# Token-major chunks with a 65th normaliser column in the last mixer of a two-layer hybrid step

**Profile.** One profiled execution on the slowest core, in us unless ns is written; L12 is line 12 of the kernel. 1 busy time (PEld: TensorE's weight loads), 2 busy tenths in 40 slices (PEclk: granted clock), 3 DMA queues, 4 the chain that ended last, 5 costly groups with the idle time before them and its releaser, 6 DMA issues.

```text
span 3005.0 us, 43935 instructions
## 1 busy us (share of the span) xinstructions
PE 2848.2 (95%) x18088; PEld 2510.0 (84%) x18088; DVE 1359.4 (45%) x2323; ACT 1118.0 (37%) x1732; POOL 1453.1 (48%) x912
## 2 busy tenths in 40 slices
PE   7998988899989999999999999999999999999998
PEld 6878766677767798889988887878889779999998
DVE  6637246556725545534442366554652433222222
ACT  5442334452342544343332344443333243322232
POOL 3336333446623744446653564434763365555553
PEclk9999999999989999999999999999999999999999
DMA  4322222332222332222221242322322134223232
GB/s 164 113 78 75 81 64 78 100 110 81 83 87 73 113 126 83 87 71 85 85 78 63 72 148 85 99 72 92 97 79 86 51 97 152 92 92 92 92 92 85
DMA packets 85717, 274.34 MB, mean 91 GB/s; under 512 B 9482, under 2 KB 10762, under 8 KB 85520
## 3 DMA queue, kind: packets, MB, share of 16 engines
q1 hardware_dynamic: 71312, 243.23, 26.0%
q10 hardware_dynamic: 14208, 28.31, 2.7%
HBM read 251.31 MB, written 20.19 MB: 90 GB/s over the span
## 4 chain that ended last, share of the span: by engine, by line
PE 77%; DVE 8%; POOL 4%; ACT 3%; issue 2%; DMA 1%; ACTq 0%; DVEq 0%; POOLq 0%; SPq 0%
PE pj L631 22%; PE pj L633 22%; PE pj L632 22%; DVE sl L1632 2%; PE pm L715 2%; POOL w_lo L1521 2%; PE pm L885 1%; ACT w_hi L1041 1%; POOL m_lo L1605 1%; PE pm L981 1%; PE pm L959 1%; PE pm L989 1%; DMA out_y<-res 1%; DVE wide L2063 1%; DVE sl L2177 0%
## 5 line engine op out<-in xcount | busy, mean ns | idle before, releaser
L1521 POOL TENSOR_TENSOR w_lo<-w_raw,w_hi 128x1024 fp32r<-128x1024 f32 x428 | 1051.7, 2461 | 995.4 <-ACT w_hi L1041 995.2
L631 PE MATMUL pj<-m_hi,w_hi 128*128 128x260 f32 (+1 forms) x2320 | 747.6, 322 | 15.4 <-POOL m_lo L1605 5.9
L633 PE MATMUL pj<-m_hi,w_lo 128*128 128x260 f32 (+1 forms) x2320 | 732.1, 316 | 0.0
L632 PE MATMUL pj<-m_lo,w_hi 128*128 128x260 f32 (+1 forms) x2320 | 731.6, 315 | 0.0
L631 PE MATMUL pj<-hid,w_hi 128*128 128x260 f32 (+1 forms) x1920 | 631.6, 329 | 23.9 <-POOL hid L1598 9.8
L633 PE MATMUL pj<-hid,w_lo 128*128 128x260 f32 (+1 forms) x1920 | 621.2, 324 | 0.0
L1041 ACT ACTIVATE w_hi<-w_raw 128x1024 fp32r<-128x1024 f32 x428 | 447.8, 1051 | 390.3 <-PE pj L633 364.1
L632 PE MATMUL pj<-hid,w_hi 128*128 128x260 f32 (+1 forms) x1536 | 497.1, 324 | 0.0
L631 PEld LDWEIGHTS pj<-m_hi,w_hi 128*128 128x128 f32 x2320 | 441.8, 190 | 54.6 <-POOL w_lo L1521 10.5
L632 PEld LDWEIGHTS pj<-m_lo,w_hi 128*128 128x128 f32 x2320 | 441.3, 190 | 31.4 <-issue 3.6
L633 PEld LDWEIGHTS pj<-m_hi,w_lo 128*128 128x128 f32 x2320 | 441.6, 190 | 28.5
(11 more groups left out here) (305 smaller groups left out, 3316.0 us busy)
## 6 DMA issues: line engine op xcount, KB each, us to landing
w_raw<-in_w SPq DMA_DIRECT2D x428, 512.0 KB, 3.5
out_e<-stage SPq DMA_DIRECT2D x23, 260.0 KB, 3.7
sl<-out_e SPq DMA_DIRECT2D x23, 260.0 KB, 4.1
out_y<-res ACTq DMA_DIRECT2D x16, 260.0 KB, 4.7
out_y<-res ACTq DMA_DIRECT2D x16, 256.0 KB, 4.7
x_b<-in_x SPq DMA_DIRECT2D x4, 520.0 KB, 13.6
res<-in_x ACTq DMA_DIRECT2D x8, 260.0 KB, 4.6
res<-out_y ACTq DMA_DIRECT2D x8, 260.0 KB, 5.2
```

The source lines that it names most:

```text
L631: pe.matmul(out, wh, hi[:, k, c0:c1], start=(k == 0), stop=False)
L632: pe.matmul(out, wh, lo[:, k, c0:c1], start=False, stop=False)
L633: last = pe.matmul(out, wl, hi[:, k, c0:c1], start=False, stop=(k == n - 1))
L1521: pool.tensor_tensor(w_lo[:, j % RAW_BUFS, :], w_raw[:, j % RAW_BUFS, :], w_hi[:, j % HI_BUFS, :].bitcast(F32), ALU.subtract).then_inc(lo_ ...
```

**Old kernel.**

- median of 3 runs: 3012.87 us (3012.63 to 3017.95)
- the profiled execution, its own time: 3006.86 us
- its span: 3005.0 us
- TensorE matmul busy: 2848.2 us (95%), 18088 instructions
- TensorE weight load busy (overlaps): 2510.0 us (84%)
- VectorE busy: 1359.4 us (45%)
- ScalarE busy: 1118.0 us (37%)
- GpSimd busy: 1453.1 us (48%)
- mean granted TensorE clock: 0.974 of full speed
- TensorE's share of the chain that ended last: 77%
- DMA: 274.34 MB, mean 91 GB/s

**Task.**

```python
def _mlstm_chunk(carry, inp):
    c0, n0, m0 = carry
    q, k, v, ig, logf = inp
    ...
    fcum = jnp.cumsum(logf, axis=1)
    a_inter = fcum + m0f[:, None, :]
    dmat = fcum[:, :, None, :] - fcum[:, None, :, :] + ig[:, None, :, :]
    dmat = jnp.where(causal[None, :, :, None], dmat, NEG_BIG)
    m_t = jnp.maximum(a_inter, jnp.max(dmat, axis=2))
    wmat = jnp.exp(dmat - m_t[:, :, None, :])
    s = jnp.einsum('bthd,bshd->btsh', qf, kf) * wmat
    inter = jnp.exp(a_inter - m_t)
    num = inter[..., None] * jnp.einsum('bthd,bhde->bthe', qf, c0f) + jnp.einsum('btsh,bshe->bthe', s, vf)
    den = inter * jnp.einsum('bthd,bhd->bth', qf, n0f) + jnp.sum(s, axis=2)
    h = num / jnp.maximum(jnp.abs(den), jnp.exp(-m_t))[..., None]
    ...
    w_end = jnp.exp(g_end - m_new[:, None])
    decay0 = jnp.exp(f_end - m_new)
    c_new = decay0[..., None, None] * c0f + jnp.einsum('bsh,bshd,bshe->bhde', w_end, kf, vf)
    n_new = decay0[..., None] * n0f + jnp.einsum('bsh,bshd->bhd', w_end, kf)
```

**Modification.** The chunk is computed with the tokens on the partitions. Values and state get a 65th column per head: ones in the values (`vc` is filled with 1.0 once, and the values are copied around that column), the normaliser in the state. So one matmul per head gives numerator and denominator (`mc_state` for the part of the carried state, unscaled queries on one half of the array's rows each; the products with `att` for the part inside the chunk), and one matmul per pair of heads gives the state's and the normaliser's update. The scale `inter`, which GpSimd applied to the queries (`qe`), becomes a per-token scalar in VectorE's four combining instructions; absolute value, maximum, reciprocal and product are made on [128, 4] and [128, 4, 64]. ScalarE copies the state's part out of PSUM. The result is brought back to channel-major by two transposes and a ScalarE copy, which makes `mden` a step with TensorE work. The `mprep` products go; `inter` and `exp(-m)` of the tokens come by four-row transposes in `rowsT`, and what is needed per channel (the chunk's last column and the samples' values) by small products there. In the list of steps one step of `AFTER`, ('mprep', 3), is replaced by ('mc', 0, 1).

```diff
@@ -21,6 +21,7 @@
 W = HALF + DEC
 NC = HALF // CH
 NLEV = 7
+HV = 65
 NEG = -1e30
 EPS = 1e-6
 FF_STEPS = 8
@@ -64,9 +65,9 @@
 
 DENSE = ('job', 'ahead', 'wout', 'up', 'down', 'ple')
 AUX = ('xin', 'sq', 'pdma', 'resid', 'pload', 'pend', 'ys', 'kvload', 'load', 'lam')
-NO_PE = ('rows', 'conv', 'lru', 'ropeE', 'hprep', 'hE', 'hQ', 'soft', 'mden', 'supd', 'sout', 'gfin', 'send')
+NO_PE = ('rows', 'conv', 'lru', 'ropeE', 'hprep', 'hE', 'hQ', 'soft', 'supd', 'sout', 'gfin', 'mprep', 'send')
 WEIGHT = dict(rows=0.7, conv=1.0, gate=0.7, lru=1.0, rope=0.7, ropeE=0.7, rot=1.0, vt=0.6, attn=1.6, hprep=1.0, hE=1.2, hQ=0.8,
-              hP=1.3, mprep=0.4, mc=1.0, mden=1.0, gnorm=0.8, load=0.0, xin=0.3)
+              hP=1.3, mc=1.0, mden=1.0, gnorm=0.8, load=0.0, xin=0.3)
 
 
 def take(q, *names):
@@ -108,7 +109,7 @@
     else:
         o += take(q, 'cg0') + [('gnorm', q, 0)] + take(q, 'cg1', 'dv0') + [('gfin', q, 0)] + take(q, 'dv1')
         o += [('gfin', q, 1), ('vt', q, 3), ('vt', q, 4)] + take(q, 'dq0', 'dq1', 'dk0', 'dk1', 'do0', 'do1')
-    o += [('mprep', q, n) for n in range(5 if b else 4)]
+    o += [('mprep', q)] if b else []
     o += [('mc', q, 0, 0), ('mc', q, 0, 1)]
     for c in range(NC):
         o += ([('mc', q, c + 1, 0)] if c + 1 < NC else []) + [('mden', q, c)] + ([('mc', q, c + 1, 1)] if c + 1 < NC else [])
@@ -160,7 +161,7 @@
          ('attn', 2): 1, ('attn', 3): 1, ('attn', 4): 1, ('hE', 0, 0): 1, ('hE', 0, 1): 1, ('hE', 0, 2): 1, ('hQ', 0): 1,
          ('hP', 0, 0): 1, ('hP', 0, 1): 1, ('hP', 0, 2): 1, ('hP', 1, 0): 1, ('hP', 1, 1): 1, ('hP', 1, 2): 1,
          ('hP', 2, 0): 1, ('hP', 2, 1): 1, ('hP', 2, 2): 1, ('hP', 3, 0): 1, ('hP', 3, 1): 1, ('hP', 3, 2): 1,
-         ('mprep', 3): 1, ('mc', 0, 0): 1, ('mden', 0): 1, ('mden', 1): 1, ('mden', 2): 1, ('gnorm', 1): 1}
+         ('mc', 0, 0): 1, ('mc', 0, 1): 1, ('mden', 0): 1, ('mden', 1): 1, ('mden', 2): 1, ('gnorm', 1): 1}
 
 
 def _order():
@@ -243,7 +244,7 @@
         if part == 'pe':
             if what in ('gate', 'gnorm'):
                 names = [x + (i,) for i in range(2)]
-            elif what in ('rope', 'rot', 'norm1', 'norm2') or what == 'mprep' and x[2] < 4:
+            elif what in ('rope', 'rot', 'norm1', 'norm2'):
                 names = [x]
             else:
                 names = []
@@ -361,20 +362,21 @@
         ktok, _ = sb("ktok", [P, 2, CH])
         h_st, _ = sb("h_st", [P, 2, CH])
         lev4, _ = sb("lev4", [P, 2, CH])
-        mc_st, _ = sb("mc_st", [P, 2, 2, CH])
+        mc_st, _ = sb("mc_st", [P, 2, HV])
+        mpk, _ = sb("mpk", [P, 64])
         vb, _ = sb("vb", [P, NC + 1, CH])
-        vc, _ = sb("vc", [P, NC, 2 * CH])
+        vc, _ = sb("vc", [P, NC, 4 * HV])
         kx, _ = sb("kx", [P, CH + W])
...
@@ -404,7 +406,6 @@
         rows8, row_z, row_t1, row_t2, row_ln, row_f, row_b = (slot(a) for a in (8, 6, 7, 2, 3, 4, 5))
         early = flat(6, 2)[:, 0:8 * CH].rearrange("p (n t) -> p n t", n=8)
         q_diag = flat(15, 2)[:, 0:8 * CH].rearrange("p (l j h t) -> p l j h t", l=4, j=2, h=2)
-        den_w = flat(15)[:, 0:2 * CH].rearrange("p (j t) -> p j t", j=2)
         kc_t = flat(6, 2)[:, 0:DEC * P].rearrange("p (b s) -> p b s", b=DEC)
         vc_t = vcs.rearrange("p (b d) -> p b d", b=DEC)
         sa_s = flat(13, 2)[0:4, 0:DEC * P]
@@ -420,6 +421,18 @@
         def halves(x, l):
             v = x.rearrange("p j (n two b) -> p j n two b", two=2, b=1 << l)
             return v[:, :, :, 0, :], v[:, :, :, 1, :]
+
+        def num(c):
+            return flat(15)[:, c % 2 * 4 * HV:(c % 2 + 1) * 4 * HV].rearrange("p (h e) -> p h e", e=HV)
+
+        def h_tok(c):
+            return flat(15, 2)[:, W + c % 2 * 256:W + c % 2 * 256 + 256]
+
+        def den(c):
+            return mpk[:, 56 + c % 2 * 4:60 + c % 2 * 4]
+
+        def v_of(c, h):
+            return vc[:, c, h * HV:h * HV + 64]
 
         def hs_half(h):
             return slot(6 + h)[:, 0:512]
...
@@ -724,8 +737,22 @@
                     cc = slice(c * CH, (c + 1) * CH)
                     pe.matmul(pm[:, 3, c * 8:c * 8 + 4], row_b[0:4, cc], ident[0:4, 0:4], is_transpose=True,
                               start=True, stop=True)
-                    last = pe.matmul(pm[:, 4, c * 8:c * 8 + 4], row_b[32:36, cc], ident[32:36, 32:36],
-                                     is_transpose=True, start=True, stop=True)
+                    pe.matmul(pm[:, 4, c * 8:c * 8 + 4], row_b[32:36, cc], ident[32:36, 32:36],
+                              is_transpose=True, start=True, stop=True)
+                    pe.matmul(pm[:, 3, 32 + c * 8:32 + c * 8 + 4], row_z[0:4, cc], ident[0:4, 0:4], is_transpose=True,
+                              start=True, stop=True)
+                    pe.matmul(pm[:, 4, 32 + c * 8:32 + c * 8 + 4], rows8[32:36, cc], ident[32:36, 32:36],
+                              is_transpose=True, start=True, stop=True)
+                for j in range(2):
+                    to = slice(j * P, (j + 1) * P)
+                    last = pe.matmul(pm[:, 3, 64 + j * NC:64 + (j + 1) * NC], sel[0:4, to], row_z[0:4, CH - 1:HALF:CH],
+                                     start=True, stop=True)
+                    if q % 2:
+                        at = 72 + j * DEC
+                        pe.matmul(pm[:, 3, at:at + DEC], sel[0:4, to], rows8[0:4, S0:W], start=True, stop=True)
+                        pe.matmul(pm[:, 3, at + 2 * DEC:at + 3 * DEC], sel[0:4, to], row_z[0:4, S0:W], start=True, stop=True)
+                        last = pe.matmul(pm[:, 4, at - 8:at - 8 + DEC], sel[32:36, to], rows8[32:36, S0:W],
+                                         start=True, stop=True)
                 last.then_inc(rows_t, 1)
 
             def gate(x):
@@ -904,13 +931,13 @@
                                   skip_group_check=True)
                     for j in range(2):
                         for hh in range(2):
-                            v0 = (2 * j + hh) * 64
-                            last = pe.matmul(pm[64 * hh:64 * hh + 64, 2, j * CH:(j + 1) * CH], vc[:, c, v0:v0 + 64],
+                            last = pe.matmul(pm[64 * hh:64 * hh + 64, 2, j * CH:(j + 1) * CH], v_of(c, 2 * j + hh),
                                              att[:, 2 * j + hh, :], start=False, stop=(hh == 1), skip_group_check=True)
                     last.then_inc(hc_ot, 1)
                     pe.wait_ge(hc_tc, g + 1)
                     for j in range(2):
-                        last = pe.matmul(pm[:, 3, j * P:(j + 1) * P], ktok[:, j, :], vc[:, c, j * P:(j + 1) * P],
+                        last = pe.matmul(pm[:, 3, j * P:(j + 1) * P], ktok[:, j, :],
+                                         vc[:, c, 2 * j * HV:(2 * j + 2) * HV].rearrange("p (h e) -> p h e", e=HV)[:, :, 0:64],
                                          start=True, stop=True)
                     last.then_inc(hc_ot, 1)
 
...
@@ -927,17 +955,20 @@
                     pe.wait_ge(nm_a, 4 * q + 2 * g + j + 1)
                     mix(MIX[x + (j,)], q, blk, slot((9 if g else 11) + j))
 
-            def mprep(x):
-                q, n = x[1:]
-                if n == 4:
-                    pe.wait_ge(hc_sv, NC * (q + 1))
-                    for j in range(2):
-                        last = pe.matmul(pm[:, 3, j * 8:j * 8 + 8], sel[0:4, j * P:(j + 1) * P],
-                                         rows8[0:4, S0:S0 + DEC], start=True, stop=True)
-                    last.then_inc(mp_t, 1)
-                    return
-                at = 64 if n < 2 else 32
-                mix(MIX[x], q, sel[at:at + 4, n % 2 * P:(n % 2 + 1) * P], rows8[at:at + 4, :])
+            def mc_state(q, c):
+                g, cc = NC * q + c, slice(c * CH, (c + 1) * CH)
+                qs = slot(SLOT['dq0'], 2)
+                if g:
+                    pe.wait_ge(mc_n, g)
+                    pe.wait_ge(mc_sv, g)
+                if c == 0:
+                    pe.wait_ge(rows_c, q + 1)
+                    pe.wait_ge(vt_c, 5 * q + 5)
+                for j in range(2):
+                    for hh in range(2):
+                        r = slice(64 * hh, 64 * hh + 64)
+                        last = pe.matmul(pm[:, 3 + hh, j * HV:(j + 1) * HV], qs[r, j, cc], mc_st[r, j, :], start=True, stop=True)
+                last.then_inc(mc_t, 1)
 
             def mc(x):
                 q, c, s = x[1:]
@@ -946,12 +977,15 @@
                 if s == 0:
                     if c == 0:
                         pe.wait_ge(rnd, 2)
-                        mixed(pe, MIX[('mprep', q, 3)] + len(TILES[q % 2]))
+                        mixed(pe, MIX[('gnorm', q, 0, 1)] + len(TILES[q % 2]))
                         for name in ('dq0', 'dq1', 'dk0', 'dk1'):
                             evicted(pe, ('job', q, name))
                     else:
-                        for w in (mc_w, mc_s, mc_k):
+                        pe.wait_ge(mc_w, 2 * g)
+                        for w in (mc_s, mc_k):
                             pe.wait_ge(w, g)
```

(217 more changed lines are left out.)

**Estimate beforehand.** TensorE, busy 2848.2 of 3005.0 us, was taken as the bound. About -15 us of TensorE work, -6 us of waiting and 1 us for a longer chain gave -20 us, from 3012.87 to 2993 us, range 2976 to 3007.

**Outcome.** The kernel now needs 1.3% less time.

The changed kernel takes 2971.55 us (2969.13 to 2972.54), the kernel before 3014.73 us beside it; the ratio is 0.9866, 95% interval 0.9848 to 0.9885. The change saves 1.3%, about 40 us, twice the 20 us that were forecast. A repetition in another session gave 2974.1 us against 3012.99 us (0.9869, interval 0.9846 to 0.9893).

A forecast was written before the change was run, and what follows sets the result against it.

The forecast's parts named there:

- The chunk's products save 0.5 us each, 8 us: TensorE's numerator, denominator and update passes per chunk: from 3.00 to 2.5 us, saving 8 us over 16 chunks.
- The four-row broadcasts go, 15 us and about 1 of small products: TensorE's broadcasts of four rows disappear, 8.9 + 6.2 = 15.1 us, with some 1 us of small products.
- The row step grows by up to 9 us, 0.125 us a pass: Row step on TensorE: 32 added transposes and 40 passes of a few columns, at most 9 us.
- A pass of fewer columns is hardly shorter, since it waits for its weights: Chunk passes on TensorE: still 0.125 us each with fewer columns, because each waits for its weights.
- TensorE's wait of 11.5 us before the state products is halved, and 1 us is added by the longer chain: -5 us: TensorE's idle time before the state products: half goes, -6 us; VectorE's longer chain before the first pass's transposes costs 1 us.
- The strongest way to the other side, 3022 us: Division's chain exposed about 2 us more every chunk, row step delaying ScalarE: 10 us slower; slower had chance 0.07.
- The base: Time of the kernel before from which the forecast started, 3012.87 us.

**Why the prediction had the direction and half the size.**

The forecast was 2993 us in a range of 2976 to 3007 us; the kernel took 2971.6 us. The direction and the mechanism were right, the size was not: -20 us forecast, -41 to -43 us measured (against 3012.87 us, from which the forecast started, and 3014.73 us beside it).

**The main cause of the gain is TensorE work that is gone.** TensorE is busy for 95% of the span before and after, and the last mixer's products stand between dense products on it. In the changed kernel, with the broadcasts put back as unread products 13 us returned (2996.0 us in the median; the difference is read at equal granted clock, from one straight line of time against clock through all executions); with the chunk's separate normaliser products put back 16 us (2983.2 us); with both 28 us (3005.5 us against 2974.1 us beside it, 31 us in the medians). That is 28.2 of the 35.1 us by which the kernels differ at equal clock. Counted in the traces from the start of one matmul to the start of the next, the broadcasts put back take 16.8 us and the normaliser products 18.7 us. The load of the engines beside TensorE (a reciprocal and a maximum of 128x256 on VectorE and a product on GpSimd for each chunk), put back off every chain, cost 2.5 us.

Point by point:

- *The chunk's products save 0.5 us each, 8 us; afterwards a chunk takes 2.5 us.* This is the step that failed most. At full clock a chunk went from 3.00 us to 1.96 us (1.26 for the products and the update, 0.49 for the state products, 0.21 for the transposes), so it saved 1.04 us and not 0.5. The old chunk was taken for 24 passes (instructions of TensorE), but it had 32, of which 16 use half of the array's columns and start in pairs 0.11 us apart; so 12 new passes were priced at 0.125 us each, 1.5 us, and took 1.26 us. The state products were priced at 0.64 us and the transposes at 0.37 us by distances that reach to the start of another kind of product, and took 0.49 and 0.21 us. Over all sixteen chunks 14.0 us were saved, from 53.7 to 39.7 us counted from start to start, and not 16.6: three of the old chunks but seven of the new ones stood wholly or in part in stretches at the lower of the two clock levels, 1.2 GHz, where the time of either about doubles. Why more of the new ones stood there was not tested. Whole chunks, first of the kernel before and then of the changed one (the first line of each is what TensorE did before its clock fell at 1610.4 and at 1588.0 us: busy for 9.74 and 9.78 of 10.60 us; columns: stretch, length, busy time of TensorE, weight load, VectorE, ScalarE and GpSimd, granted clock, DMA share, GB/s):

```profile
1600.00:1610.60 10.60, 9.74 (x37) 6.00 (x37) 1.87 (x3) 5.47 (x8) 3.13 (x2) 0.99 0.31 99
...
1614.91:1620.53 5.62, 5.62 (x33) 5.07 (x33) 0.00 (x0) 0.38 (x1) 0.73 (x1) 0.50 0.00 0
...
392.83:395.83 3.00, 3.00 (x33) 2.71 (x33) 0.19 (x1) 0.38 (x1) 0.73 (x1) 1.00 0.00 0
```

```profile
1577.40:1588.00 10.60, 9.78 (x58) 7.70 (x56) 1.81 (x3) 4.32 (x8) 2.40 (x1) 1.00 0.34 99
...
1596.02:1600.12 4.10, 4.10 (x24) 3.65 (x23) 1.60 (x5) 0.77 (x2) 0.00 (x0) 0.50 0.00 0
2317.04:2321.14 4.10, 4.10 (x24) 3.65 (x23) 1.60 (x5) 0.77 (x2) 0.00 (x0) 0.50 0.02 6
```

- *The four-row broadcasts go, 15 us and about 1 of small products.* Nearly right; 18.0 us went from the groups concerned. The broadcasts themselves were 14.5 us of it from start to start, the small products 0.8; the rest went from products of the same helper that the change leaves as they are.

- *The row step grows by up to 9 us, 0.125 us a pass.* Mis-sized; it grew by 4.5 us. The transposes of four rows start in pairs, four in about 0.13 us, 0.03 us each. The timeline of the changed kernel's first row step:

```profile
96.90 0.20 PE L742 MATMUL pm<-cst,sl 4*128 4x4 f32 x1
96.91 0.20 PE L744 MATMUL pm<-cst,sl 4*128 4x4 f32 x1
96.96 0.20 PE L738 MATMUL pm<-cst,sl 4*128 4x4 f32 x1
96.97 0.20 PE L740 MATMUL pm<-cst,sl 4*128 4x4 f32 x1
97.03 0.20 PE L742 MATMUL pm<-cst,sl 4*128 4x4 f32 x1
```

- *A pass of fewer columns is hardly shorter, since it waits for its weights.* That the columns hardly count held: within a group, passes on the whole array start 0.112 us apart in the median at 128 columns (the old state products) and at 65 (the new products with the scores), and per pass the groups of 65 and of 130 columns take the same 0.105 us (eight passes from 379.33 to 380.17 us, four from 380.17 to 380.59 us). That the load of the weights sets this distance was not tested by a run. So the gain lies in the number of passes (32 a chunk before, 20 and two transposes after), not in the narrower columns. The Trainium skill, page "TensorE: Matmul & The Clock Gate", section "LDWEIGHTS (loading the stationary operand)", says that a weight load goes by the columns of the stationary operand and not by the rows that are used. The trace agrees: the loads of the four-row products of `mprep` took 184 ns in the median and those of the 128-row state products 192 ns, both with 128 columns.

- *TensorE's wait of 11.5 us before the state products is halved, and 1 us is added by the longer chain: -5 us.* That wait went altogether, but 7.9 us came back: 3.5 us before the transposes and 4.3 us before the products with the decayed scores, which now wait for VectorE where the state products used to stand ahead of them. Inside the chunk the balance is -3.7 us. Another 5 us of idle time went outside the chunk. Before the products of the helper that also made the broadcasts it fell from 35.9 to 29.5 us, again 29.3 us in a second trace of the changed kernel; with the broadcasts put back it was 33.6 us. The one change in the order of steps was not tested by itself. The mechanism itself was: with a maximum and a reciprocal of 128x256 put ahead of the division on VectorE the idle time before the transposes rose from 3.5 to 12.5 us and the kernel took 2995.0 us, 16 us more at equal clock.

- *The strongest way to the other side, 3022 us:* the division's chain exposed at every chunk. It did not come, since reciprocal and maximum now run on [128, 4]: 0.17, 0.16 and 0.18 us for the three small instructions in most chunks, where one reciprocal of 128x256 took 1.75 us. The run with the longer chain shows that the danger was real.

- *The base.* The rows were read in an execution of 3006.86 us at a clock of 0.974, while 20 later executions of the kernel before had 0.969 to 0.975, 0.972 in the mean; the changed kernel's eight had 0.974 in the mean. By the slope of 1.95 us for 0.001 that is about 3 us of the measured gain, beyond the 38.1 us between the two profiled spans. Whether the change raises the clock was not settled: the versions with work or waits put back had anything from 0.968 to 0.979.

What is left, 6.9 us at equal clock with both parts of the work put back, is of the size of what the traces leave: all idle time was 156.8 us before the change and 147.4 us with both put back, and the state products' fall from 19.2 to 9.7 us is nearly made up by 8.5 us of new transposes and row products. It was not taken apart further.

**What to carry to other kernels.**

Where TensorE is busy for 95% and small products stand between large ones, count the time of passes from start to start, over all occurrences and not in one, and keep passes on half of the array apart from whole ones: 24 passes counted where 32 ran, and distances that ended at another kind of product, made 8 us of 14 in one of the two largest terms here. A normaliser as one more column of the values costs almost nothing and removes whole products, and it shrinks the division's maximum and reciprocal from 128x256 to 128x4. Of the relief of the other engines only what lies ahead of TensorE's next operand counts much (the same instructions of VectorE cost 2.5 us off the chain and 16 us on it). Compare runs at their granted clock before a difference of a few tenths of a per cent is explained.

**What the runs showed of the hardware.**

- Executions of one kernel on one core follow the mean granted clock: 2970.2 us at 0.976, 2981.0 us at 0.970.
- Fp32 transposes of four rows that alternate between rows 0 to 3 and 32 to 35 occupy TensorE for 0.03 us each, although each record is 0.20 us long and each weight load 0.137 us.
- A reciprocal of 128x256 on VectorE takes 1.75 us, a maximum of the same size 0.42 us; of 128x4 they take 0.18 and 0.16 us (medians; some of the maxima took longer, up to 2.3 us).
- Fp32 passes on the whole array start 0.112 us apart in the median within a group, whether 65 or 128 columns move; four passes of 130 columns take 0.42 us.
